# Load order, head bias, last block's order, scheduling rules and the place of the MLP's squares in a four-layer encoder

**Profile.** One profiled execution on the slowest core, in us unless ns is written; L12 is line 12 of the kernel. 1 busy time (PEld: TensorE's weight loads), 2 busy tenths in 40 slices (PEclk: granted clock), 3 DMA queues, 4 the chain that ended last, 5 costly groups with the idle time before them and its releaser, 6 DMA issues.

```text
span 2982.1 us, 48212 instructions; the slowest of 8 cores (2965.0 to 2982.1 us)
## 1 busy us (share of the span) xinstructions
PE 2817.1 (94%) x14770; PEld 1334.1 (45%) x14770; DVE 1894.0 (64%) x4298; ACT 1162.4 (39%) x1888; POOL 570.7 (19%) x994
## 2 busy tenths in 40 slices
PE   3799979999999999999999999999999999999996
PEld 1344434444444444444444444444444444444443
DVE  1546464677665766677667776767766676677336
ACT  2442434254532544336352454524443263522111
POOL 2341414121111111111111111111111111111001
PEclk7899999999999999999999999999999999999998
DMA  9468878796657567557566557575666575745652
GB/s 206 67 101 124 130 106 132 113 143 106 100 86 113 85 98 103 87 91 118 84 107 100 85 93 107 80 125 82 100 100 99 85 113 82 113 66 124 99 77 79
DMA packets 283505, 306.28 MB, mean 103 GB/s; under 512 B 12120, under 2 KB 274936, under 8 KB 283256
## 3 DMA queue, kind: packets, MB, share of 16 engines
q0 software_dynamic: 272512, 269.04, 61.0%
q1 hardware_dynamic: 10496, 34.09, 3.8%
q10 hardware_dynamic: 248, 0.08, 0.0%
HBM read 563.56 MB, written 8.65 MB: 192 GB/s over the span
## 4 chain that ended last, share of the span: by engine, by line
PE 79%; DVE 7%; DMA 5%; issue 4%; ACT 3%; another core or an unknown queue 1%; DVEq 0%; POOL 0%; ACTq 0%; SPq 0%; POOLq 0%
PE PS L956 27%; PE PS L947 26%; PE PS L843 12%; PE PS L930 7%; DMA MR<-w_in 3%; PE PS L885 2%; PE PS L939 2%; DVE WS L1181 2%; DMA FR<-w_ff 1%; PE PS L827 1%; ACT HN L1082 1%; DVE YM L1275 1%; DVE C L1257 1%; ACT H L1095 0%
## 5 line engine op out<-in xcount | busy, mean ns | idle before, releaser
L947 PE MATMUL PS<-XB,FR 128*128 128x512 bf16 x4096 | 918.1, 380 | 22.4 <-DMA FR<-w_ff 9.2
L956 PE MATMUL PS<-FR,H 128*128 128x512 bf16 x4096 | 920.9, 380 | 12.4 <-DVE H L1324 6.8
L956 PEld LDWEIGHTS PS<-FR,H 128*128 128x128 bf16 x4096 | 397.9, 98 | 489.7 <-issue 27.4
L947 PEld LDWEIGHTS PS<-XB,FR 128*128 128x128 bf16 x4096 | 395.8, 98 | 491.8 <-issue 35.9
L843 PE MATMUL PS<-XB,MR 128*128 128x512 bf16 x1984 | 462.5, 381 | 12.9 <-DMA MR<-w_in 9.8
L1324 DVE TENSOR_TENSOR H<-H 128x512 bf16<-128x512 bf16 x512 | 213.5, 424 | 405.8 <-ACT H L1095 400.8
L1095 ACT ACTIVATE H<-PS 128x512 bf16<-128x512 f32 x512 | 292.4, 599 | 421.6 <-PE PS L947 420.6
L1337 DVE TENSOR_TENSOR XF<-XF,PS 128x512 f32<-128x512 f32 x384 | 256.6, 685 | 162.5 <-PE PS L956 162.1
L984 ACT ACTIVATE XH<-XF 128x1024 bf16<-128x1024 f32 x112 | 118.5, 1058 | 474.6 <-DVE XF L1318 474.6
L843 PEld LDWEIGHTS PS<-XB,MR 128*128 128x128 bf16 x1984 | 186.2, 98 | 226.2 <-issue 25.5
L634 POOL DMA_DIRECT2D FR<-w_ff x144 | 129.2, 898 | 588.7 <-PE PS L947 318.8
(11 more groups left out here) (140 smaller groups left out, 2652.2 us busy)
## 6 DMA issues: line engine op xcount, KB each, us to landing
FR<-w_ff POOLq DMA_DIRECT2D x144, 1024.0 KB, 9.7
MR<-w_in POOLq DMA_DIRECT2D x77, 1024.0 KB, 10.3
MR<-w_out POOLq DMA_DIRECT2D x32, 1024.0 KB, 10.3
XF<-x SPq DMA_DIRECT2D x16, 512.0 KB, 15.8
LNG<-ln_g SPq DMA_DIRECT2D x16, 512.0 KB, 5.7
LNB<-ln_b SPq DMA_DIRECT2D x16, 512.0 KB, 6.6
y<-XF SPq DMA_DIRECT2D x16, 512.0 KB, 2.8
FR<-w_in POOLq DMA_DIRECT2D x3, 1024.0 KB, 44.0
```

The source lines that it names most:

```text
L947: ins = e.matmul(ps[:, :], lhsT=W[:, k, (j % 4) * 128:(j % 4 + 1) * 128], rhs=XB[:, k, tok], start=k == 0, stop=k == 7)
L956: ins = e.matmul(ps[:, :], lhsT=H[:, j, p:p + 128], rhs=W[:, j, :], start=j == 0, stop=j == 7)
```

**Old kernel.**

| what | value |
|---|---|
| time, median of 3 (lowest to highest) | 2984.92 us (2981.68 to 3024.87) |
| the profiled execution's own time | 2983.48 us |
| its span, slowest core (all cores) | 2982.1 us (2965.0 to 2982.1) |
| busy PE / DVE / ACT / POOL | 94% / 64% / 39% / 19% of the span |
| squares, DVE line 1324, x512 | 213.5 us, 424 ns each |
| relus, ACT line 1095, x512 | 292.4 us, 599 ns each |
| chain that ended last | PE 79%, DVE 7%, DMA 5%, issue 4%, ACT 3% |
| the first segment's three weight tiles in FR | issued from 4.32 us, median 44.0 us to landing |
| w_pool's tile WP | issued at 9.10 us, 68.7 us to landing |

**Reference program.**

```python
def hybrid_mixer(x, w_in, b_gate, w_conv, hn_g, w_pool, pool_scale, w_out):
    B, S, _ = x.shape
    u = x @ w_in
    qk = jax.nn.silu(causal_conv(u[..., OFF_Q:OFF_V], w_conv)).astype(jnp.float32)
...
    h = mlstm_chunkwise(q, k, v, i_pre, f_pre).reshape(B, S, N_MLSTM_HEADS, HEAD_DIM)
    mu = h.mean(-1, keepdims=True)
    var = jnp.square(h - mu).mean(-1, keepdims=True)
    h = ((h - mu) * lax.rsqrt(var + LN_EPS)).reshape(B, S, D_MLSTM) * hn_g.astype(jnp.float32)
    y_m = (jax.nn.sigmoid(u[..., OFF_O:OFF_P].astype(jnp.float32)) * h).astype(x.dtype)
    y_p = multiscale_pool(u[..., OFF_P:D_IN], w_pool, pool_scale)
    return jnp.concatenate([y_m, y_p], axis=-1) @ w_out

def squared_relu_mlp(x, w1, w2):
    return jnp.square(jax.nn.relu(x @ w1)) @ w2

def reference(x, w_in, b_gate, ...):
    for l in range(DEPTH):
        mix = hybrid_mixer(x, w_in[l], b_gate[l], w_conv[l], hn_g[l], w_pool[l], pool_scale[l], w_out[l])
        x = layer_norm(ALPHA * x + mix, ln1_g[l], ln1_b[l])
        x = layer_norm(ALPHA * x + squared_relu_mlp(x, w_ff1[l], w_ff2[l]), ln2_g[l], ln2_b[l])
    return x
```

**Change tried.**

- Loads: w_pool's tile is issued fourth instead of last of GpSimd's opening loads, after those for the gate, o and q; the first four tiles of x have a semaphore each, and the transposes of the parameters move from the front to the first gate step.
- Heads' bias: the negative mean times the reciprocal deviation of the head norm is computed on GpSimd from a negated mean (DVE), instead of on DVE after GpSimd's power.
- Tail: in the last quarter of the last block each segment runs its f1 and its f2 before the next one; the last weight tile goes into an MR buffer.
- Order: LEAD goes from 1.6 to 2.5, with a second rule (CALM, LATE) that takes an MLP step when DVE's modelled time is more than 4 us behind PE's; the second norm of a block waits for the first norm of the next; the modelled durations change.
- Squares: the scheduler assigns each f1 tile's square to DVE or ACT in advance, whichever its model says ends first.

```diff
 MRING = 2
 FBANKS = (0, 1, 2, 3, 4, 5, 6, 7)
 MBANKS = (0, 1, 2, 3, 4, 5, 6, 7)
-LEAD = 1.6
+LEAD = 2.5
+CALM = 1.0
+LATE = 4.0
 DMA_US = 7.5
 DMA_LAT = 3.0
 DVE_FROM = 1
 ROWS_US = 7.0
 GT_AT = (1, 2, 4)
-X_AT = (13.0, 46.0, 56.0, 66.0)
+X_AT = (6.0, 46.0, 56.0, 66.0)
+X_STEP = 2.6
...
+Step = namedtuple("Step", "kind l s i b banks sq")
 Want = namedtuple("Want", "kind l s i b")
...
@@ -108,9 +112,14 @@
     return w
-def mlp_stream(b, l, segs):
+def mlp_stream(b, l, segs, last):
     w = []
     for q in range(4):
+        if q == 3 and b == last:
+            for s in segs:
+                w += [Want("f1", l, s, (q, j), b) for j in range(8)]
+                w += [Want("f2", l, s, (q, hf, c), b) for c in range(4) for hf in range(2)]
+            continue
         for wt in range(2):
             w += [Want("f1", l, s, (q, j), b) for s in segs for j in range(4 * wt, 4 * wt + 4)]
         if q < 3:
...
@@ -121,9 +130,9 @@
 N_BANKS = {"dconv": 0, "silu": 0, "gt2": 2, "oo": 2, "dc": 2, "gt0": 0, "hn": 0, "cast0": 0, "lns1": 0, "lna1": 0, "lns2": 0, "lna2": 0}
-U = 0.2139
+U = 0.2157
 PE_US = {"gate": 8 * U, "o": 8 * U, "pool": 8 * U, "proj": 8 * U, "v": 8 * U, "outp": 8 * U, "f1": 8 * U, "f2": 8 * U, "conv": 4 * U,
-         "pmap": U, "gt1": 0.3, "gt2": 0.5, "gt3": 0.3, "ktr": 0.45, "s": 0.4, "oo": 1.1, "dc": 0.5, "ht": 0.45, "tr0": 0.9, "tr1": 0.9, "tr2": 0.9}
+         "pmap": U, "gt1": 0.13, "gt2": 0.34, "gt3": 0.22, "ktr": 0.22, "s": 0.22, "oo": 0.45, "dc": 0.24, "ht": 0.22, "tr0": 0.45, "tr1": 0.45, "tr2": 0.45}
 SEM = 0.12
...
@@ -166,11 +175,11 @@
     if k == "s":
         return [("DVE", 0.7, ["PE"], 1)]
     if k == "oo":
-        return [("DVE", 3.0, ["PE"], 0), ("POOL", 1.1, ["DVE"], 0)]
+        return [("DVE", 3.15, ["PE"], 0), ("POOL", 1.5, ["DVE"], 0)]
     if k == "dc":
         return [("DVE", 1.7 if i < 3 else 0.9, ["PE"], 1)] + ([("ACT", 0.65, ["DVE"], 0)] if i < 3 else [])
     if k == "hn":
-        return [("DVE", 0.2, [("oo", l, s, i, "POOL")], 0), ("ACT", 1.9, ["DVE"] + ([("ht", l, s, i - 1, "PE")] if i else []), 0)]
+        return [("ACT", 1.9, [("oo", l, s, i, "POOL")] + ([("ht", l, s, i - 1, "PE")] if i else []), 0)]
     if k == "ht":
         return [("DVE", 1.4, ["PE"], 1)]
     if k == "outp":
@@ -189,7 +198,7 @@
     if k in ("tr0", "tr1", "tr2"):
         return [("ACT", 1.05, ["PE"], 1)]
     if k == "f1":
-        return [("ACT", 0.6, ["PE"], 1), ("DVE", 0.45, ["ACT"], 0)]
+        return [("ACT", 0.62, ["PE"], 1), ("SQ", 0.0, ["ACT"], 0)]
     return [("DVE", 0.7, ["PE"], 1)]
...
 M_LAST = (("o", 3), ("proj", 3), ("proj", 7), ("pool", 3), ("v", 3), ("outp", 3), ("outp", 7))
 M_FIRST = {("o", 0): 0, ("proj", 0): 1, ("proj", 4): 2, ("v", 0): 3, ("pool", 0): 4, ("outp", 0): 5, ("outp", 4): 6}
+def x_at(x):
+    return X_AT[x.s] + (X_STEP * x.i if x.s == 0 else 0.0)
...
-        mlp += mlp_stream(b, l, segs)
+        mlp += mlp_stream(b, l, segs, len(blks) - 1)
         for s in segs:
             norm2 += norm_stream(2, l, s, l == L - 1)
         n0 = l * NSEG + segs[-1] + 1
         n1 = n0 if b + 1 == len(blks) else blks[b + 1][0] * NSEG + blks[b + 1][1][-1] + 1
         share.append((n0 * per_seg, n1 * per_seg, 64 * len(segs)))
+    after = {}
+    for b, (l, segs) in enumerate(blks):
+        nl, ns = blks[min(b + 1, len(blks) - 1)]
+        for s in segs:
+            after[(l, s)] = ("lna1", nl, ns[-1], 3, "DVE")
     streams = {"norm2": norm2, "norm1": norm1, "mixer": mixer, "mlp": mlp}
     pos = dict.fromkeys(streams, 0)
...
@@ -314,17 +334,21 @@
                     return None
                 t = max(t, landed["m"][wi])
             if n == "mlp":
-                wi = x.b * 16 + x.i[0] * 4 + (x.i[1] // 4 if x.kind == "f1" else 2 + x.i[1])
-                if wi >= len(landed["f"]):
+                wi, ring = x.b * 16 + x.i[0] * 4 + (x.i[1] // 4 if x.kind == "f1" else 2 + x.i[1]), "f"
+                if wi == len(blks) * 16 - 1:
+                    wi, ring = len(order) * 7, "m"
+                if wi >= len(landed[ring]):
                     return None
-                t = max(t, landed["f"][wi])
+                t = max(t, landed[ring][wi])
             return t
         deps = []
         for p in parts(x):
             deps += [d for d in p[2] if not isinstance(d, str)]
         t = need_time(deps)
         if t is not None and x.kind == "cast0":
-            t = max(t, X_AT[x.s])
+            t = max(t, x_at(x))
+        if x.kind == "lns2" and after[(x.l, x.s)] not in end:
+            return None
         if t is not None and x.kind in ("lna1", "lna2") and rows not in (None, (x.kind, x.l)):
             if rows_i < 3:
                 return None
@@ -345,7 +369,9 @@
                 if b != cur:
                     cur, mlp_done = b, 0
                 m0, m1, fu = share[b]
-                if mixer_done > m0 + (m1 - m0) * LEAD * mlp_done / fu:
+                ahead = mixer_done - m0
+                part = (m1 - m0) * mlp_done / fu
+                if ahead > part * LEAD or (free["DVE"] - free["PE"] > LATE and ahead > part * CALM):
                     pick = "mlp"
         else:
             pick = min((n for n in at if at[n] is not None), key=lambda n: at[n])
@@ -374,8 +400,17 @@
                     landed["f"].append(free["DMA"] + DMA_LAT)
         if pick == "mixer":
             mixer_done += 1
+        sq = None
         for eng, us, deps, frees in parts(x):
-            t = max([free[eng], X_AT[x.s] if x.kind == "cast0" else 0.0] + [end[d if not isinstance(d, str) else key + (d,)] + SEM for d in deps])
+            if eng == "SQ":
+                hr = end[key + ("ACT",)] + SEM
+                dve, act = max(free["DVE"], hr) + 0.45, max(free["ACT"], hr) + 0.62
+                sq = "DVE" if dve <= act else "ACT"
+                free[sq] = dve if sq == "DVE" else act
+                end[key + ("SQ",)] = free[sq]
+                continue
+            t = max([free[eng], x_at(x) if x.kind == "cast0" else 0.0] + [end[d if not isinstance(d, str) else key + (d,)] + SEM for d in deps])
             if eng == "POOL" and x.kind == "proj" and us > 1:
                 end[key + ("DG",)] = t + us
             if x.kind in ("lna1", "lna2") and eng == "DVE":
@@ -394,7 +429,7 @@
             ob = [bk for st in reversed(steps[-60:]) if st.kind == "oo" and st.i == x.i for bk, u in st.banks][:2]
             for bk in ob:
                 bank_free[bk] = free["ACT"]
-        steps.append(Step(x.kind, x.l, x.s, x.i, x.b, tuple(banks)))
+        steps.append(Step(x.kind, x.l, x.s, x.i, x.b, tuple(banks), sq))
     return steps, idle, free["PE"]
...
@@ -650,7 +692,9 @@
             fill_m(0)
             fill_gw(0)
-            for nm in (1, 4, 2, 3):
+            fill_m(1)
+            fill_wp(0)
+            for nm in (4, 2, 3):
                 fill_m(nm)
             nm = 5
             e.memset(ONESR[:], 1.0).then_inc(consts_made, 1)
@@ -663,8 +707,7 @@
                 e.affine_select(out=dst[:], in_=ONESF, pattern=[[1, 128]], compare_op=op, fill=0.0, base=0,
                                 channel_multiplier=-1).then_inc(consts_made, 1)
             q.wait_ge(consts_made, 22)
-            fill_wp(0)
-            for kind, l, s, i, b, banks in steps:
+            for kind, l, s, i, b, banks, sq in steps:
                 g = l * 4 + s
                 if kind == "gate":
                     if s == NSEG - 1 and l + 1 < L:
@@ -706,11 +749,12 @@
                     e.tensor_copy(out=PHALO[:, i, :], in_=PB[i % 2][:, 512:528]).then_inc(pool_phalo, 1)
                 elif kind == "oo":
                     n = g * 4 + i
-                    q.wait_ge(dve_hs, n * 13 + 13)
+                    q.wait_ge(dve_hs, n * 14 + 14)
                     if n >= 2:
                         q.wait_ge(act_hn, n - 1)
-                        q.wait_ge(dve_nb, n - 1)
                     e.tensor_tensor(out=SS[i % 2][:, :], in0=VE[i % 2][:, :], in1=NHALF[:, :], op=ALU.pow).then_inc(pool_ss, 1)
+                    q.wait_ge(pool_ss, n + 1)
+                    e.tensor_tensor(out=NB[i % 2][:, :], in0=MN[i % 2][:, :], in1=SS[i % 2][:, :], op=ALU.mult).then_inc(pool_nb, 1)
                 elif kind in ("lns1", "lns2"):
                     w = int(kind[3])
                     n = g * 4 + i
...
@@ -741,7 +785,7 @@
             def load_x(s):
                 for c in range(4):
                     t = s * 4 + c
-                    e.dma_start(out=XF[:, t, :], in_=x_d[t * 128:(t + 1) * 128, :]).then_inc(x_landed[s], 16)
+                    e.dma_start(out=XF[:, t, :], in_=x_d[t * 128:(t + 1) * 128, :]).then_inc(x_landed[s] if s else x0_landed[c], 16)
             def load_g(r):
                 kind, l = runs[r]
...
@@ -807,18 +851,26 @@
             def use_f(b, qq, i):
                 n = b * 16 + qq * 4 + i
+                if n == len(blks) * 16 - 1:
+                    m = L * NSEG * 7
+                    q.wait_ge(m_landed[m_slot(m)[1]], 16 * (m_use(m) + 1))
```

(75 more changed lines are left out.)

**Predicted.** The prediction took TensorE to bound the kernel from 300 to 2850 us, busy 2490 of 2550 us. Its terms, 33 + 11 + 15 = 59 us off 2985, gave 2926 us, range 2900 to 2952.

**Effect.** The edit saved 3.1% of the run time.

The kernel after takes 2890.46 us, the median of 4 runs (2889.62 to 2892.15). Against the kernel before, the ratio is 0.969 with a 95% interval of 0.9666 to 0.9713: faster, by about 94 us. In some executions, here and in the experiments, the cores of one die or of both ran longer at a lower granted clock (up to 3480 us for the kernel before); all comparisons, and the medians given, leave those executions out.

A forecast was written before the change was run, and what follows sets the result against it.

The forecast's parts named there:

- Opening: Up to v's projections: w_pool's tile issued fourth starts v near 82 instead of 113.6 us, 31 us; single x tiles, 2.
- Tail: After TensorE's end: norms of one segment run under the other's matmuls, leaving half of DVE's 21.6 us, 11 us off.
- Middle: From 300 to 2850 us: squares and new order reach only TensorE's 60 us of idle; a quarter, 15 us, is gained.
- The heads' bias: In the head norms: its gain lies within the 15 us for squares and order, with no size of its own.
- The squares: Of DVE's 213 us of squares, about half go to ACT at 0.6 us each, 154 us more on an engine at 39%.
- The way to the other side: Opening limited by bandwidth gains 0, a third of ACT's 154 us of squares delays TensorE: about 3024 us; chance slower 0.03.

**Why the prediction missed its range.**

The forecast was 2926 us with a range of 2900 to 2952; the kernel takes 2890.5 us. The direction was right and the gain of 94 us was under-estimated at 59.

The main cause of the measured outcome is in two parts. First, the early load of w_pool's tile: in the kernel before it took 33 us off by itself (2985.2 to 2951.9 us), as TensorE no longer waits 36 us for it. Second, the new order of steps together with the heads' bias on GpSimd: with both undone the kernel took 2947.0 us, with both 2890.5, 56.5 us, while either alone gave 13 us (the bias) or nothing (the order, 12 us slower by the medians, with overlapping intervals). The rest is small: between the kernel with the load alone (2951.9 us) and the one with both undone (2947.0 us) lie the squares, the tail and the finer loads of x, some 5 us together, which is at the limit of what these sets can tell. Squares shared with ACT gave at most 7 us in the final order, and the tail is 8 us shorter by the trace; no run undid the tail alone.

- **Opening, 33 us.** The step was that v would start 31 us earlier, since the next wait is for the k weights, and that single tiles of x give 2 us more. v started 31.2 us earlier, and the load alone gave 33 us. The mechanism was right, and the size was in part luck. The wait for k's weights was there, but two steps of the path were off and cancelled: the weights landed some 50.7 us after their issue (44 was taken from before), so that k's projections began at 56.9 us and not at 51, and from there to v it took 25.5 us and not 31. Of that 31, 1.8 us was a misreading, as the piece at 82.6 us begins with a pooling projection and k's starts near 84.4. Beyond that, the waits for DVE on the way went from 7.0 to 3.2 us. The 2 us for x did not show: with the load alone v started at 82.9 us, with all of the change at 82.4.
- **Tail, 11 us.** It was that half of DVE's 21.6 us after TensorE's end would stay. The whole tail, from TensorE's end to the span's, went from 24.3 to 16.3 us: 8 us, so the term was 3 us too large, and the mechanism fits, though no run tested it alone.
- **Middle, 15 us: the step that failed.** It was that squares and order can only reach TensorE's 60 us of idle from 300 to 2850 us, that a quarter of it is a fair share, and that the heads' bias is within that. Between v's start and TensorE's end the kernel lost 54 us. The pool was drawn too small: TensorE's idle over that whole part was 79.6 us and fell by 37 to 42.7, and its busy time, taken as fixed, fell by 17 us more, of which the clock, whose mean over some 480 us behind v's start rose from 0.96 to 0.98, is some 10 us by an estimate from these means. And the quarter had nothing behind it: nearly half of the idle time went. What carried it was the order and the bias together, 56.5 us, where the prediction had 15 us for both and the squares.
- **The heads' bias.** The prediction put it within the 15 us, without a term or a reason of its own. With it back on DVE in the same order the kernel took 2955.4 us (one execution), 65 us more, as the head norm's output on ACT came late and TensorE waited 34.5 us for it, nearly all of that for the banks that it reads. The page before showed ACT idle for 177.0 us ahead of that output, for this instruction of 0.15 us. But that figure by itself doesn't say what the instruction costs: in the old order, with 161.7 us of such idle time, TensorE waited 3.3 us for the head norm, and moving the bias gave 13 us. The idle time said where to look, not how much was there.
- **The squares.** Half of them were to go to ACT. 124 of 512 went, and ACT's busy time rose by 83 us, from 1162.4 to 1245.3, not by 154. With all of them back on DVE in the same order it took 2897.8 us, 7 us more, which is not clear of noise.
- **The way to the other side, 3024 us.** It asked for an opening limited by DMA that moves the wait on, and for ACT's squares to hold up evacuations. The first came only in small, as a new wait of 4.7 us for k's weights, and the load's gain of 33 us was kept whole. The second did not: taking the squares off ACT made the kernel no faster.

How the order's 44 us arise was tested by putting its three parts back one by one: TensorE's old durations in the scheduler cost 23 us, the old LEAD without CALM 19 us, and leaving out the hold of the second norm 45 us. Of the hold's own, what was shown is that it keeps the other two from a stall at the last segment, where without it TensorE stood 36 us since the norm's rows were in use for another norm. Which steps the new durations and LEAD move to gain their 23 and 19 us was not followed. Left open too is why an order made by the new rules for a bias on DVE (2959.3 us) is no better than one by the old rules (2947.0 us).

**What to carry to other kernels.**

An idle engine off the critical path is not harmless when what it waits to do frees a buffer of the engine that bounds the kernel: follow who waits for its output. A tiny step in the list of a busy engine that takes its work in turn is as late as its place in the line and not as its length (0.15 us here, 3.9 us late in the chunk looked at); try it on the engine that makes its input. What that is worth depends on the order around it: 13 us in one order here and some 65 in another, at nearly the same lateness. Parts of a change to a statically ordered kernel don't add, so test them in a square, with and without each other, before one is dropped as worthless.

**What the runs showed that was not expected.**

The time of such a kernel hangs strongly on the order that the greedy scheduler makes: with the same steps, and at most 17 of 512 squares moved between ACT and DVE, its rules and durations moved it between 2890.5 and 2935.3 us, 1.5%. One pair of norm rows, 512 KB each to load, can cost 27 us in one piece when two norms want it in the wrong order. And a transfer that is tiny by itself, w_pool's tile of 128 KB, landed 68.7 us after its issue at the end of the opening's queue and 25.1 us after it in fourth place.
